# The odd layer divided by stream: the context's half beside the expert steps of the layer before, the latents' half on two lanes of buffers

### Which function is being tuned?

```python
for l in range(DEPTH):                       # DEPTH = 2
    last = l == DEPTH - 1
    hx = _rms(x) * (1.0 + mx[1]) + mx[0]
    hc = _rms(ctx) * (1.0 + mc[1]) + mc[0]
    ...                                      # l = 0: _even_mixer, l = 1: _odd_mixer
    x = x + mx[2] * ox
    x = x + mx[5] * _peer(_rms(x) * (1.0 + mx[4]) + mx[3], ...)
    if not last:
        ctx = ctx + mc[2] * oc
        ctx = ctx + mc[5] * _peer(_rms(ctx) * (1.0 + mc[4]) + mc[3], ...)

def _odd_mixer(hx, hc, w_in, conv_w, a_log, dt_bias, o_norm, w_out, with_ctx):
    qx, kx, vx, zx, gx, bx = _dn_project(hx, w_in, conv_w, a_log, dt_bias)
    qc, kc, vc, zc, gcx, bc = _dn_project(hc, w_in, conv_w, a_log, dt_bias)
    for d, rev in enumerate((False, True)):
        o_c, s_c = _dn_direction(qc, kc, vc, gcx[d], bc[d], s0, rev)
        o_x, _ = _dn_direction(qx, kx, vx, gx[d], bx[d], s_c, rev)
    ...

# _gated_delta_chunked: a triangular solve per chunk of 64 tokens, then the scan over the chunks
sol = lax.linalg.triangular_solve(jnp.eye(C) + L, rhs, left_side=True, lower=True, unit_diagonal=True)
def step(s, xs):
    v_new = uu - ww @ s
    o = qd @ s + aa @ v_new
    s = s * gl + kd.T @ v_new
```

### Which lines change?

The odd layer's work is divided by stream. The context's norm, projection (k and v only), inverse and scan become side work of layer 0's expert steps, behind the side work that was there, and begin no sooner than slot 274. VectorE does the row scaling there that GpSimd did. The constants and eight pieces of the projection's weights (1 MB each) are loaded for it during the expert steps, and the latents load the same pieces again later. The latents' half follows the expert steps: projection of 24 blocks over 256 tokens, then four groups on two lanes of buffers, two groups at a time, with scans of four chunks that start from the context's states. ScalarE moves the scan's outputs out of PSUM. The vectors of layer 1's modulation are loaded once, during the latents' groups. What side work is left after the last slot is issued behind it.

```diff
 def weave(main, side, rate):
     due = 0.0
     for slot, _ in enumerate(main):
         while side is not None and due <= slot:
             w = next(side, None)
             if w is None:
                 side = None
+            elif w < 0:
+                due = max(due, -w)
             else:
                 due += w / rate
-    assert side is None
+    if side is not None:
...
+        GF = Feed(side_slots, g_ld, ada(0, 20, 24) + [W_EVIN + i for i in (6, 7, 0, 1, 2, 3, 4, 5)] + run(W_EVOUT, 4) + run(W_WQ[0], 8) + ada(1, 0, 24) + run(W_DNIN + 4, 8))
         H = Feed(dn_slots, h_ld, run(W_DNIN, 16) + run(W_DNOUT, 4) + run(W_WQ[1], 8))
...
                 ins.then_inc(y_free, 1)
                 nc.vector.wait_ge(y_free, TILE0[l] + 2 * l + i + 1)
                 ins = nc.vector.tensor_tensor(R[:, t, :], R[:, t, :], ytmp, ALU.add)
-                r_ready.give(ins) if t == NT - 1 else dv(ins)
+                r_ready.give(ins) if t in (CTX_TILES - 1, NT - 1) else dv(ins)
             for n in range(2):
                 for _ in dve_route(dv, l, n):
@@ -1320,6 +1212,8 @@
                             pass
                     yield
             weights(steps - 1)
+            for k_ in range(TOPK):
+                yield
             residual(steps // HEADS - 1)
             nc.vector.wait_ge(r_ready.sem, r_ready.made)
...
+        def lane_of(get, x):
+            b = Box()
+            b.kT = get(512).rearrange("p (h t) -> p h t", h=2)
...
+            return b
+        O = [Box(), Box()]
+        oc, ox = O
+        oc.k = two(big[:, AT_HT:AT_HT + 2048])
...
+        sp_x = Space((8192, 16384), (AT_HT + 2048, AT_HT + 4096), (AT_CONV, AT_CDN), (AT_CDN + PART_W["dn"], AT_ROW))
+        ox.L = [lane_of(sp_x.get, True) for _ in range(2)]
+        ox.vn, ox.vns = [], []
+        for _ in range(2):
+            ox.vn.append(quad(sp_x.get(512)))
+            ox.vns.append([quad(sp_x.get(512)) for _ in range(2)])
+        oc.dq, oc.sc = [Pipe(bank[2:4], sem("ctx_dn_full"), sem("ctx_dn_free"))], [Pipe((bank[4],), sem("ctx_scan_full"), sem("ctx_scan_free"))]
+        ox.dq = [Pipe(bank[2 + 2 * i:4 + 2 * i], sem(f"dn_full{i}"), sem(f"dn_free{i}")) for i in range(2)]
+        ox.sc = [Pipe((bank[6 + i],), sem(f"scan_full{i}"), sem(f"scan_free{i}")) for i in range(2)]
         pad_ready = Signal(sem("conv_padding_ready"))
...
+            yield PROJ_W
+            for q in range(len(blocks) + 3):
+                if q < len(blocks):
+                    i = blocks[q]
+                    if i % 2 == 0:
+                        j, w = feed.get(nc.tensor, W_DNIN + i // 2)
                     b = pa.open(nc.tensor)
                     for kk in range(KD):
+                        last = nc.tensor.matmul(b[:, 0:XW], w[:, kk, (i % 2) * P:(i % 2 + 1) * P], o.hT[:, kk, :],
                                                 start=(kk == 0), stop=(kk == KD - 1))
                     pa.close(last)
...
+        INV_W = 1.0
+        def pe_inv(s, i, gp):
+            o, b_, dq = O[s], O[s].L[i], O[s].dq[i]
...
+            yield INV_W
+            yield INV_W
+            for li in range(1, LAST + 1):
+                level_ready.take(nc.tensor)
+                if s:
+                    block_ready.take(nc.tensor)
                 b = pa.open(nc.tensor)
                 for v in range(4):
+                    last = nc.tensor.matmul(b[:, v * P:(v + 1) * P], b_.CT[:, v, :], b_.Xc[:, v, :], start=True, stop=True)
                 pa.close(last)
+                mark["reach", s, gp, li] = pa.closed
+                job = pa.opened
+                yield INV_W
+                nc.tensor.wait_ge(pa.free, job)
...
+        def dve_masks(b_, s, li):
+            mask = over_units(lvl[:, li, 1])
+            nc.vector.tensor_tensor(b_.Xc, b_.X, mask, ALU.mult)
+            level_ready.give(nc.vector.tensor_tensor(b_.XTo, b_.XT, mask, ALU.mult))
...
+            dve_masks(b_, s, 1)
+            yield INV_W
+            for li in range(1, LAST + 1):
+                yield INV_W
+                if s == 0:
+                    nc.vector.wait_ge(pa.full, mark["reach", s, gp, li])
+                    if li < LAST:
+                        dv.put(nc.vector.tensor_tensor(b_.CT, b_.LT, over_units(lvl[:, li + 1, 0]), ALU.mult))
+                    if li == 1:
+                        dv.put(scale_rows(nc.vector, b_.vb[1], o.v, 1, cols, o.beta, gp))
+                    elif li == 2:
+                        dv.put(scale_rows(nc.vector, b_.kb[1], o.k, 1, cols, o.bek, gp))
+                    elif li == LAST:
+                        dv.put(scale_rows(nc.vector, b_.vb[0], o.v, 0, cols, o.beta, gp))
+                        dv.put(scale_rows(nc.vector, b_.kb[0], o.k, 0, cols, o.bek, gp))
+                yield 2 * INV_W
+                if li < LAST:
+                    b = dq.take(nc.vector)
...
+        def pool_inv(i, gp):
+            o, b_ = ox, ox.L[i]
...
+                    nc.gpsimd.wait_ge(pa.free, mark["lt", 1, gp])
+                else:
+                    nc.gpsimd.wait_ge(pa.full, mark["reach", 1, gp, li - 1])
+                block_ready.give(nc.gpsimd.tensor_tensor(b_.CT, b_.LT, over_units(lvl[:, li, 0]), ALU.mult))
+                if li == 1:
+                    scale_rows(nc.gpsimd, b_.qem[:, 0], ox.q, 0, cols, o.eg, gp)
...
+        def pe_scan(s, i, gp):
+            o, b_, sc = O[s], O[s].L[i], O[s].sc[i]
+            S = Sall[:, gp]
+            nc.tensor.wait_ge(pa.free, mark["rhs", s, gp])
+            for n in range(4):
+                s_ready.take(nc.tensor)
+                b = sc.open(nc.tensor)
+                for u in range(4):
+                    r, c = chunk_of(n, u % 2)
+                    rows = slice(c * CH, (c + 1) * CH)
+                    last = nc.tensor.matmul(b[rows, u * P:(u + 1) * P], b_.w[:, r, u, rows], S[:, u, :], start=True, stop=True)
+                sc.close(last)
+                yield SCAN_W
+                yield SCAN_W
+                vn_ready.take(nc.tensor)
+                if s:
                     b = pa.open(nc.tensor)
                     for u in range(4):
...
+        def side_by_side(*parts):
+            parts = list(parts)
+            while parts:
+                ws = []
+                for p in list(parts):
+                    w = next(p, None)
+                    if w is None:
+                        parts.remove(p)
+                    else:
+                        ws.append(w)
+                if ws:
+                    yield max(ws)
+        def groups_ctx(inv, scan):
+            yield from inv(0, 0, 0)
+            for gp in range(1, NG):
+                yield from side_by_side(inv(0, 0, gp), scan(0, 0, gp - 1))
+            yield from scan(0, 0, NG - 1)
+        def groups_x(inv, scan):
+            yield from side_by_side(inv(1, 0, 0), inv(1, 1, 1))
+            yield from side_by_side(inv(1, 0, 2), scan(1, 0, 0), inv(1, 1, 3), scan(1, 1, 1))
+            yield from side_by_side(scan(1, 0, 2), scan(1, 1, 3))
+        def pe_odd(s, feed):
+            yield from pe_odd_norm(s)
+            yield from pe_odd_project(s, feed)
+            yield from (groups_x if s else groups_ctx)(pe_inv, pe_scan)
+            if s == 0:
+                oc.sc[0].drain(nc.tensor)
...
@@ -2105,6 +2214,10 @@
             yield from pe_even(1, GF)
             yield from pe_wq(0, 1, GF, hTs, range(8))
             yield from pe_ada_side(NEXT_LAYER, NEXT_TURNED)
+            yield -CTX_DONE
+            fs.drain(nc.tensor)
+            fo[1].drain(nc.tensor)
+            yield from pe_odd(0, GF)
...
+            sp.wait_ge(xn_ready.sem, 8)
+            sp.dma_start(cdn, c_dn).then_inc(d_ld, 16)
             for n in range(24, 50):
                 if n < 48:
                     GF.load(sp, wstream, n)
                     bias_load(sp, n)
                 if n >= 26:
                     row_store(sp, n - 2)
-            sp.wait_ge(y_free, NT)
-            sp.dma_start(cdn, c_dn).then_inc(d_ld, 16)
+            for j in range(48, 56):
+                GF.load(sp, wstream, j)
             sp.wait_ge(v_read, NT * HEADS * TOPK)
             for j in range(len(H.order)):
                 if j == 16:
-                    sp.wait_ge(*mark["dn_done"])
+                    for done in mark["dn_done"]:
+                        sp.wait_ge(*done)
                 H.load(sp, wstream, j)
             sp.wait_ge(r_ready.sem, r_ready.made)
...
```

More of the change, by code:

```diff
@@ L1048, in dve_even @@
             yield from dve_norm2(dv, s)
[L1050 to L1159, removed]
+        def pool_vectors():
+            rows_stored(nc.gpsimd, 47)
+            nc.gpsimd.wait_ge(rhs_ready.sem, rhs_ready.made)
+            nc.gpsimd.wait_ge(inv_ready.sem, inv_ready.made)
+            for dst, part in ((gate1x, 2), (shift2x, 3), (scale2x, 4), (gate2l, 5)):
+                vector_load(nc.gpsimd, dst, 1, 1, part, bc_ld)
@@ new lines, in two, with quad, quads, gates_of @@
+        def two(v):
```

(209 more changed lines are left out.)

1051 lines of the change are left out of this document (500 added, 551 removed).

### Where does the old version spend its time?

The page is one execution under the profiler, slowest core; times in us unless marked ns, Lnnn a source line. Parts: engine busy times, 40 slices in busy tenths (PEclk is TensorE's granted clock), DMA queues, the critical chain, the costliest instruction groups (busy, mean ns, idle before and its releaser), DMA issues.

```text
span 3371.9 us, 28914 instructions
## 1 busy us (share of the span) xinstructions
PE 2709.5 (80%) x9388; PEld 1468.9 (44%) x9388; DVE 1954.4 (58%) x4583; ACT 703.0 (21%) x1643; POOL 1763.6 (52%) x1667
## 2 busy tenths in 40 slices
PE   8888887898899999777777997676665767777777
PEld 5556453454555333222223645575565622222222
DVE  1335548777564655666652365678753466666653
ACT  2221222333121211222222222111110122222221
POOL 1003658777676776777774000233210277777775
PEclk9999999999999999999999898887777899999999
DMA  7345989999999999999998120000003499999998
GB/s 299 125 144 208 369 324 351 355 355 346 411 394 386 411 412 411 409 409 409 408 408 311 69 75 13 1 1 1 1 1 112 134 370 407 408 407 378 405 406 336
DMA packets 243667, 942.62 MB, mean 280 GB/s; under 512 B 28416, under 2 KB 28864, under 8 KB 228544
## 3 DMA queue, kind: packets, MB, share of 16 engines
q0 software_dynamic: 223472, 809.16, 61.9%
q1 hardware_dynamic: 20048, 131.62, 10.3%
HBM read 939.52 MB, written 1.15 MB: 279 GB/s over the span
## 4 chain that ended last, share of the span: by engine, by line
PE 45%; DMA 18%; POOL 15%; DVE 11%; issue 8%; ACT 3%; SPq 0%; DVEq 0%; ACTq 0%; POOLq 0%
POOL big L1197 15%; PE bank L1377 15%; DMA big<-in_peer_v_dram,big 15%; PE bank L970 5%; PE bank L1511 4%; PE bank L388 3%; PE bank L515 3%; DMA big<-in_peer_u_dram,big 2%; PE bank L1126 2%; PE bank L902 2%; DVE big L1935 1%; PE bank L776 1%; DMA big<-mods_scratch 1%; DVE big L1995 1%; PE bank L1793 1%
## 5 line engine op out<-in xcount | busy, mean ns | idle before, releaser
L1377 PE MATMUL bank<-big 128*128 128x512 f32 x3072 | 1479.9, 615 | 377.5 <-DMA big<-in_peer_v_dram,big 259.9
L1309 DVE SCALAR_TENSOR_TENSOR big<-big 128x1024 f32<-128x1024 f32 x768 | 937.5, 1222 | 605.6 <-DMA big<-in_peer_u_dram,big 603.5
L1377 PEld LDWEIGHTS bank<-big 128*128 128x128 f32 x3072 | 541.4, 191 | 1223.7 <-DMA big<-in_peer_v_dram,big 646.1
L1197 POOL DMA_INDIRECT big<-in_peer_u_dram,big x768 | 811.7, 1057 | 384.9 <-issue 231.1
L1197 POOL DMA_INDIRECT big<-in_peer_v_dram,big x768 | 822.9, 1071 | 335.5 <-PE bank L1377 182.7
L1343 ACT ACTIVATE big<-fix,big 128x128 f32<-128x128 f32 x768 | 268.4, 394 | 594.8 <-PE bank L1377 502.1
L1951 POOL TENSOR_TENSOR big<-big 128x512 f32<-128x512 f32 x40 | 54.4, 1364 | 517.6 <-ACT big L1825 454.4
L388 PE MATMUL bank<-big,cs 128*2 128x256 f32 x768 | 179.4, 388 | 18.2 <-DMA big<-in_wstream_dram 13.2
L970 PE MATMUL bank<-big 128*128 128x256 f32 x768 | 173.6, 385 | 1.7 <-ACT big L1086 1.0
L970 PEld LDWEIGHTS bank<-big 128*128 128x128 f32 x768 | 148.2, 194 | 29.9 <-issue 10.1
L1511 PE MATMUL bank<-big 128*128 128x512 f32 (+1 forms) x384 | 145.6, 534 | 6.2 <-ACT big L1558 6.2
(11 more groups left out here) (316 smaller groups left out, 2837.6 us busy)
## 6 DMA issues: line engine op xcount, KB each, us to landing
big<-in_wstream_dram SPq DMA_DIRECT2D x116, 1024.0 KB, 7.9
big<-in_peer_u_dram,big POOLq DMA_INDIRECT x768, 6.9
big<-in_peer_v_dram,big POOLq DMA_INDIRECT x768, 6.9
big<-mods_scratch POOLq DMA_DIRECT2D x7, 512.0 KB, 6.0
big<-mods_scratch SPq DMA_DIRECT2D x5, 512.0 KB, 16.0
big<-in_c_dn_dram SPq DMA_DIRECT2D x1, 1216.0 KB, 5.2
R<-in_ctx_in_dram SPq DMA_DIRECT2D x1, 1024.0 KB, 9.6
R<-in_x_dram SPq DMA_DIRECT2D x1, 1024.0 KB, 7.7
```

The source lines that it names most:

```text
L1197: nc.gpsimd.indirect_dma_start(ring[:, m % RING, :], None, tab(l, which), bass.IndirectOffsetOnAxis(idx[:, g % 4, k:k + 1], 0)).then_inc(l ...
L1309: nc.vector.scalar_tensor_tensor(out=uring[:, m % RING, :], in0=uring[:, m % RING, :], scalar=1.0, in1=hts[t // 2 if l == 0 else 0][:, t % ...
L1377: last = nc.tensor.matmul(yb[half][:, :], diag[:, m % DIAG, :], vring[:, m % RING, half * 512:(half + 1) * 512], start=(h == 0 and k_ == 0 ...
```

### What were the times without the change?

| | |
|---|---|
| median of 3 runs | 3362.5 us (3362.17 to 3363.98) |
| the profiled execution | 3373.7 us, span 3371.9 us |
| TensorE busy | 2709.5 us (80%) |
| VectorE busy | 1954.4 us (58%) |
| ScalarE busy | 703.0 us (21%) |
| GpSimd busy | 1763.6 us (52%) |
| mean granted TensorE clock | 0.936 |

### What was predicted before the run?

Gathers were taken to bound the expert slots and dependencies the odd layer. About 300 us leaving the path less 140 us more in the slots made it 160 us faster: 3200 us, range 3110 to 3275.

### Did it help?

Run time went down by 4.2%.

The changed kernel takes 3221.8 us (median of 4 runs, 3205.3 to 3242.7) against 3363.2 us before: a ratio of 0.958, 95% interval 0.952 to 0.964. The profiled execution took 3218.3 us, span 3216.4 us.

The account below looks back on a forecast made before the run.

Parts of the forecast that it names:

- What bounds the kernel there: Layer 0's expert slots are bound by gathers (DMA share 1.02), the odd layer behind them by dependencies, with no engine full.
- What leaves the path: Between layer 0's last expert slot and layer 1's queries, groups, projection, norm and loads together save about 300 us.
- The four groups of heads: In the odd layer, about 485 us becomes some 250 us for the latents alone, saving about 235 us.
- The sixteen narrower blocks: In the odd layer's projection, sixteen blocks shrink from 7.11 to 3.73 us, saving about 55 us.
- The shorter norm and the earlier loads of the vectors: In the odd layer, a norm of two tiles instead of four and earlier vector loads give some 10 us.
- What it costs: Layer 0's expert slots take 140 us more from dense side work, eight more MB of weights among them.
- The work that was to be fitted in: Beside layer 0's expert slots, some 245 units take about 182 of 200 slots; 190 us TensorE, 220 us VectorE.
- The waits between engines in program order: In the expert slots, nearly full engines wait for each other in order; included in the 140 us, not sized separately.
- TensorE's overflow: In layer 0's expert slots, TensorE needs 190 us against about 120 us free, overflowing by 70 us.
- The strongest way to the other side: Woven steps wait while gathers stand still, nothing overlaps, costing over 300 us; time 3380 us; slower given 0.03.

Follow-up runs that it names:

- another execution of the same instructions: The changed kernel with the latents' groups one at a time instead of two side by side, identical up to the end of layer 0's expert steps; 3269.3 us, ratio 0.970.

### Why was the prediction right, and which of its terms were off?

The main cause of the gain is that the context's half of the odd layer was moved out of a stretch that had the chip to itself into one that waited for gathers. Issued behind the expert steps instead of woven into them, the same half takes 363 us and the whole kernel 3424.3 us (one run, the kernel before took 3368.3 beside it), against 3221.8 us woven and 3363.2 us before. Woven, it lengthens the expert steps by 148.5 us, so some 212 us of it are hidden.

- **What bounds the kernel there.** The prediction held that the expert slots waited for gathers, with room on TensorE and VectorE, and the odd layer for its own dependencies. Right for the slots: beside the context's half, TensorE's waits for gathered rows fell from 91.9 to 5.6 us and the DMA share from 1.00 to 0.95 beside the projection and about 0.8 beside the groups: the room was used up. Right for the layer's groups too: a second lane beside the first, with the same work, made them 53 us shorter.
- **What leaves the path: 300 us forecast, 305 measured.** The four groups of heads went from 485 to 256 us, 229 of the 235 forecast. Run one at a time on the latents alone they took 309 us, so the second lane gave 53 us, and the other 176 came with leaving the context out; that ScalarE now moves the scan's outputs is in these 176 and was not tried alone. Norm and projection went from 232 to 161 us, 71. The sixteen narrower blocks, forecast at 55, now start every 4.2 us instead of every 7.8, some 58 of the 71. The shorter norm and the earlier loads of the vectors were forecast at 10 and gave some 13 ahead of the groups and 5 behind them.
- **What it costs: 140 us forecast, 148.5 measured,** and 141 in another execution of the same instructions. The work that was to be fitted in was estimated at 190 us of TensorE and 220 of VectorE and measured at 165 and 202. It fitted the slots that were left, as forecast: its last product starts at 1941.8 us, 43 us before the last slot ends. TensorE had 517 - 406 = 111 us free, so its overflow was 54 us and not 70. VectorE had 517 - 310 = 207 free and not 240, as the window from which its room was reckoned (53 of 100 us busy) was less busy than the stretch; that still covers its 202.
- **The waits between engines in program order were forecast as a lump, the rest of the 140, with no working for it.** That it came near is in part luck. These waits were more than the overflow: for 94.5 of the 148.5 us TensorE stands idle, 59.3 of them until ScalarE has made the diagonal of weights for an expert product, most of the others for VectorE. ScalarE stood at a side job until TensorE had finished a block, and made the weights' diagonals of the next expert products behind it. With the diagonals made up to two slots ahead and nothing else changed the steps ended 42.8 us sooner, 39.8 of them gained after the context's norm had started, and the kernel took 3176.3 us.
- **Which engine's load counts beside the groups.** The prediction named TensorE's overflow first. There it was rather VectorE, busy 96 of 105 us against TensorE's 85 in the middle. With 28 us of VectorE's work left out the steps ended 15.5 us sooner, with 32 us of TensorE's 10.2 us sooner, both read against ends that differ by up to 8 us without any edit; counted from the start of the context's norm it is 15.1 and 7.9. With the diagonals ahead as well, VectorE's 28 us gave 19.2.
- **The strongest way to the other side, 3380 us,** was that nothing would overlap. The kernel with the context's half issued behind the expert steps is what that looks like, 3424.3 us, and it was not the outcome. It shows too that the division by stream costs 56 us by itself, even with the second lane. Most of that is that the groups' steps are gone through twice: 278 us for the context's and 256 for the latents', 534 where both together took 485.

Open is what makes up the rest of the stretch. With the diagonals ahead it was still 623 - 517 = 106 us long, 41 us of it TensorE's overflow (557.6 - 405.6 - 111.4; TensorE's busy time is itself 13 us less there for the same work) and 65 us TensorE's idle time, in which it waited mostly for VectorE's part of the inverse and still 17.0 us for diagonals. The load is uneven, TensorE's beside the projection and VectorE's beside the groups, and each may overflow in its own stage; that, other waits in program order, and the eight weight pieces that are now loaded twice were not tried alone. With the gathers' DMA share at 0.78 to 0.95 there the pieces can hardly be a large part, but that is argued and not shown.

### What carries over to other kernels?

Work moved beside a stage that waits for memory is hidden only as far as the fuller engine has room: sum both engines' busy time over the stage, before and after, and take that overflow as the least that it costs. Here it was 54 of 148.5 us. Then look for what every engine issues behind a side job: on an engine that works in program order, the small operations that feed the main stream belong ahead of side jobs that wait for another engine. Splitting a batched stage in two so that one half can be hidden has a price of its own, here 56 us in a single run, which the hidden part has to repay first.

### What did the runs show of the hardware?

The second mask of an inverse level is a VectorE operation on 128x512 numbers from two operands in SBUF. It takes 683 to 686 ns in the 20 calls of the context's half issued behind the expert steps, where GpSimd does no arithmetic beside it. In the latents' half of the changed kernel, where GpSimd multiplies beside it, it takes 1068 ns on average, up to 1751. One of the long ones, from the timeline after:

```profile
2196.13 0.69 DVE L1815 TENSOR_TENSOR big<-big 128x512 f32<-128x512 f32 x1
2196.20 1.75 POOL L1914 TENSOR_TENSOR big<-big 128x512 f32<-128x512 f32 x1 [3.67 <-PE bank L1727]
2196.74 1.75 DVE L1816 TENSOR_TENSOR big<-big 128x512 f32<-128x512 f32 x1
```

VectorE's second operation starts inside GpSimd's and ends after it. So it is in all of the eight slow calls, of 1.53 to 1.75 us: each starts about 0.5 us inside a GpSimd multiplication. The twelve others take 0.69 us or less, and one of them (2187.35 us) had a GpSimd multiplication begin 0.24 us after it and was not slowed. With the latents' groups one at a time GpSimd makes the same multiplications, none of the 20 calls falls together with one, and all take 679 to 685 ns. The Trainium skill, "SBUF — State Buffer", section "Who interferes with whom", says that a VectorE instruction with two SBUF inputs contends with a GpSimd instruction that reads SBUF; the rows agree. The gathers that GpSimd issues did not have that effect: beside the expert steps the same operation took 686 ns on average.
